# Key pages behind the second half of a projection tile, each quad loaded by two queues, and one weight tile ahead of the index pages

## The chip, the core and the metric

The kernel runs on one core of one Trainium2 chip. The metric is the device time of one execution in microseconds (us). The engines named below are TensorE (PE in the rows, PEld for its weight loads), VectorE (DVE), ScalarE (ACT), GpSimd (POOL) and SyncE (SP). SP and POOL issue the transfers that matter here: SP on queue q1, POOL on queue q0. Both queues are served by the core's 16 DMA engines.

## The reference

One inference step of a one-layer decoder, for a prompt group (16 meta tokens and 512 prompt tokens) and a sample group (8 sequences of 4 new tokens, each with 2048 past positions in 16 pages of 128). Cut to what matters:

```python
x <- LN1(alpha*x + 0.5*SwiGLU_1(x))
x <- LN2(alpha*x + Mix(x))
x <- LN3(alpha*x + 0.5*SwiGLU_2(x))

z = h @ w_in                    # q, k, v, indexer q, indexer key, head weights, rq, rk, rv, gate
s = einsum('bqhd,bld->bqhl', qi, ki) * IDX_DIM**-0.5
score = einsum('bqhl,bqh->bql', relu(s), wi) * IDX_HEADS**-0.5
_, idx = top_k(where(visible, score, -inf), topk)
logits = einsum('bqhd,bqkhd->bqhk', q, ks) * ATT_DIM**-0.5      # over the chosen keys alone
att = einsum('bqhk,bqkhd->bqhd', softmax(logits), vs)
```

For the sample group the keys, values and indexer keys of the past lie in pages that `page_table` names. The kernel does not gather single keys: it reads every past page, forms all 2048 logits of a sequence and masks those that the top-k did not choose. The second branch of Mix is a retention with rotary position and decay. All is 32-bit floating point.

## The kernel before, in words

The tokens (16 + 512 + 32 = 560) lie along the free dimension and the features along the 128 partitions. A weight tile `w_in[t]` is 128 x 1024 (512 KB) and gives 128 output columns for all 560 tokens. The input projection has 33 such tiles, numbered t = 0 to 32: indexer queries 0 to 3, indexer key and head weights 4, q 5 to 8, k 9 to 12, v 13 to 16, rq, rk, rv and gate from 17. The tiles pass through a ring of four weight slots (`w4`, slot t % 4). SP loads a slot when TensorE has released its last tile (`w_free0` to `w_free3`).

A tile from number 4 on (the "split" tiles, up to 24) is multiplied in three passes: ScalarE writes a high part of the weights (`high_mid`, line 1073), VectorE subtracts it from the weights and keeps the low part (`low_mid`, line 1408), and TensorE forms high x high, high x low and low x high (`split_half`, line 425). A half of a tile is 280 tokens, thus 8 x 3 = 24 matmuls of 280 columns; a tile has two halves.

Two stretches of the program bear on the change.

**Tiles 4 to 8 and the prompt's indexer scores.** TensorE makes split tile 5 + n and then the scores of prompt token tile n, for n = 0 to 3, head by head (lines 576 to 591). ScalarE's order there (lines 1099 to 1112) is: empty the tile's result to `z`, make the high part of the tile two further on, then eight ReLUs of scores. So the high part of tile 7 stands ahead of the ReLUs of scores 0, and TensorE goes on with a third head only when a ReLU has released a score bank. SP, in the same stretch, loads tiles 0 to 8 into the slots and also the indexer pages of the last two sequences of the sample group (pair 3 of 4), 2 x 16 pages of 64 x 128, one DMA each, the page number read into a register before each. POOL loads the other three pairs.

**Tiles 9 to 24 and the sample group's logits.** These 16 tiles (lines 621 to 643) each carry two "key quads". A quad is page `quad` of a group of four for four sequences, thus four pages of 256 KB; TensorE multiplies each by the queries of its sequence (line 641, `ps<-dring` in the rows). The pages lie in eight slots of `kv` (in `dring`): slots 0 to 3 hold the quad of a tile's first half, slots 4 to 7 that of its second half. A slot has a semaphore for "arrived" (`k_in0` to `k_in7`) and one for "free" (`kv_free0` to `kv_free7`). SP loads all four pages of the first quads and one weight tile per projection tile (lines 343 to 345), and POOL all four pages of the second quads (lines 1777 to 1783).

While this runs VectorE searches the 256 largest scores of each sample query by rounds of `max` and `match_replace` (lines 488 to 494, then those of the prompt), with the low parts of the tiles between them at places that a table sets (`SAMPLE_LOWS`).

The order of the work is written by hand on each engine; there is no planner. The lines that set it around the change:

```python
for t in range(FIRST):                         # SP; FIRST = 9
    weight(t % 4, w_in[t])
    if t in (6, 8):
        index_pages(sp, 3, ((t - 6) // 2,))
...
for n in range(16):                            # SP
    weight((FIRST + n + 2) % 4, w_in[FIRST + n + 2])
    key_quads(sp, n // 8, n % 8 // 2, 2 * (n % 2), kvf if n else [None] * 4)
...
for quad in (1, 3):                            # POOL
    key_quads(pool, g, i + (g == 0), quad, kvf)
```

## Time and profile before

| | us |
|---|---|
| median of 3 runs | 1416.47 (1414.91 to 1416.91) |
| the profiled execution, its own time | 1412.8 |
| its span, first to last instruction | 1411.1 |
| TensorE busy in the span | 1337.9 (95%) |
| VectorE, ScalarE, GpSimd busy | 582.6, 449.4, 185.5 |
| 16 DMA engines, mean rate over the span | 125 GB/s |
| the same between 591 and 630 us | 303 GB/s at a share of 0.91 |

The profile is read from the whole to the stretch. TensorE works nearly all the time, so its idle time, and the time that its matmuls take, make the span. The chain that ended last is 90% TensorE. The stretch of tiles 4 to 8 lies between 466 and 543 us, that of tiles 9 to 24 between 556 and 695 us. The granted clock of TensorE is 0.97 of full speed on the mean (2.4 GHz), with short stretches at half (1.2 GHz), three of them between 474 and 516 us. The DMA engines are little used over most of the span and nearly full in the second stretch.

### The profile page before, as it was taken

Reading aid. Unit: us, or ns where it says so; the run is one execution under the profiler, and the core shown is the slowest. Engines: PE = TensorE matmul, PEld = TensorE weight load, DVE = VectorE, ACT = ScalarE, POOL = GpSimd, SP = SyncE. Lnnn points to the kernel's source line nnn. Section 1 sums busy time; section 2 is a strip of 40 time slices with the busy share of each in tenths; the row PEclk is TensorE's granted clock in tenths of the full one; section 3 lists DMA queues with packets and bytes.
Section 4 is the critical chain, followed back from the end, with each engine's and each line's share of the span. In section 5 each row is a group of like instructions: output and inputs, shape, how many; then the busy total and the mean of one; then the engine's idle time right before and its main releaser. Section 6 shows DMA issues by size and latency. Waiting matters only on the chain.

```text
span 1411.1 us, 27203 instructions
## 1 busy us (share of the span) xinstructions
PE 1337.9 (95%) x10402; PEld 1206.5 (86%) x10402; DVE 582.6 (41%) x1134; ACT 449.4 (32%) x704; POOL 185.5 (13%) x250
## 2 busy tenths in 40 slices
PE   6999999999998699999999989998999999999994
PEld 6999999999997675989866665566999999999994
DVE  3332332322246234887581344437533333322236
ACT  3333333321234233223231414324522222221234
POOL 0000000023423200222470030003100000000020
PEclk9999999999999879999999989999999999999997
DMA  4222222223322321899856677501222222223221
GB/s 176 90 81 82 89 87 77 89 84 105 104 85 96 118 91 35 301 303 301 272 206 221 215 239 235 183 16 45 63 87 89 89 89 89 87 62 93 86 89 64
DMA packets 69463, 176.89 MB, mean 125 GB/s; under 512 B 9681, under 2 KB 13778, under 8 KB 69138
## 3 DMA queue, kind: packets, MB, share of 16 engines
q1 hardware_dynamic: 59090, 148.09, 32.9%
q0 software_dynamic: 9440, 24.18, 5.1%
q10 hardware_dynamic: 864, 3.73, 0.7%
q8 instruction: 40, 0.66, 0.2%
q14 instruction: 29, 0.24, 0.1%
HBM read 168.93 MB, written 7.02 MB: 125 GB/s over the span
## 4 chain that ended last, share of the span: by engine, by line
PE 90%; DVE 3%; ACT 2%; DMA 2%; issue 1%; SPq 1%; POOL 0%; ACTq 0%; POOLq 0%; DVEq 0%
PE ps L399 88%; PE ps L402 2%; DMA dring<-in_k_pool 1%; SPq L296 1%; DVE scr L1382 1%; ACT scr L954 1%; SPq L268 1%; ACT xbuf L954 1%; DMA wring<-in_wu 1%; DVE rbuf L1375 0%; ACT x_high L954 0%; DVE big L1375 0%; DVE rbuf L1387 0%; DMA wring<-in_w_in 0%; DVE big L1387 0%
## 5 line engine op out<-in xcount | busy, mean ns | idle before, releaser
L399 PE MATMUL ps<-x_high,w_high 128*128 128x280 f32 (+1 forms) x1536 | 450.8, 293 | 20.4 <-DVE x_low L1282 9.5
L399 PE MATMUL ps<-x_high,w_low 128*128 128x280 f32 (+1 forms) x1408 | 410.3, 291 | 0.0
L399 PE MATMUL ps<-x_low,w_high 128*128 128x280 f32 (+1 forms) x1408 | 410.0, 291 | 0.0
L1276 DVE TENSOR_TENSOR w_low<-wring,w_high 128x1024 fp32r<-128x1024 f32 (+1 forms) x136 | 168.8, 1243 | 492.0 <-ACT w_high L954 492.0
L399 PEld LDWEIGHTS ps<-x_high,w_high 128*128 128x128 f32 x1536 | 291.3, 190 | 25.3 <-issue 21.7
L954 ACT ACTIVATE w_high<-wring 128x1024 fp32r<-128x1024 f32 x144 | 148.7, 1035 | 447.0 <-PE ps L399 431.7
L399 PEld LDWEIGHTS ps<-x_low,w_high 128*128 128x128 f32 x1408 | 267.8, 190 | 0.0
L399 PEld LDWEIGHTS ps<-x_high,w_low 128*128 128x128 f32 x1408 | 267.3, 190 | 0.0
L399 PE MATMUL ps<-h_high,w_high 128*128 128x280 f32 (+1 forms) x704 | 204.5, 290 | 0.0
L399 PE MATMUL ps<-h_high,w_low 128*128 128x280 f32 (+1 forms) x704 | 203.8, 289 | 0.0
L399 PE MATMUL ps<-h_low,w_high 128*128 128x280 f32 (+1 forms) x704 | 203.6, 289 | 0.0
L399 PEld LDWEIGHTS ps<-h_low,w_high 128*128 128x128 f32 x704 | 132.4, 188 | 0.2
L399 PEld LDWEIGHTS ps<-h_high,w_high 128*128 128x128 f32 x704 | 132.3, 188 | 0.2
L399 PEld LDWEIGHTS ps<-h_high,w_low 128*128 128x128 f32 x704 | 132.3, 188 | 0.0
L399 PE MATMUL ps<-x_high,w_lowm 128*128 128x280 f32 x336 | 99.8, 297 | 0.0
L399 PE MATMUL ps<-xbuf,wring 128*128 128x280 f32 x384 | 95.3, 405 | 4.1 <-ACT xbuf L954 4.1
L399 PEld LDWEIGHTS ps<-xbuf,wring 128*128 128x128 f32 x384 | 72.7, 193 | 23.8 <-ACT xbuf L954 4.5
L954 ACT ACTIVATE scr<-ps 128x560 f32<-128x560 f32 (+12 forms) x144 | 72.7, 525 | 54.2 <-PE ps L402 30.9
L954 ACT ACTIVATE big<-ps 128x560 f32<-128x560 f32 (+2 forms) x47 | 29.8, 633 | 176.8 <-PE ps L399 173.1
L296 POOL DMA_DIRECT2D lg<-in_i_pool x64 | 33.2, 519 | 346.6 <-issue 346.6
L399 PEld LDWEIGHTS ps<-x_high,w_lowm 128*128 128x128 f32 x336 | 65.4, 195 | 0.0
L276 POOL DMA_DIRECT2D dring<-in_k_pool x64 | 35.1, 549 | 182.2 <-PE ps L399 170.2
(228 smaller groups left out, 1551.0 us busy)
## 6 DMA issues: line engine op xcount, KB each, us to landing
dring<-in_v_pool SPq DMA_DIRECT2D x128, 256.0 KB, 3.7
wring<-in_wg SPq DMA_DIRECT2D x44, 512.0 KB, 3.6
wring<-in_wu SPq DMA_DIRECT2D x44, 512.0 KB, 3.6
wring<-in_w_in SPq DMA_DIRECT2D x33, 512.0 KB, 4.5
wring<-in_wd SPq DMA_DIRECT2D x32, 512.0 KB, 3.5
dring<-in_k_pool POOLq DMA_DIRECT2D x64, 256.0 KB, 4.4
dring<-in_k_pool SPq DMA_DIRECT2D x64, 256.0 KB, 4.2
wring<-in_wd SPq DMA_DIRECT2D x16, 384.0 KB, 3.1
```

What stands on the lines that cost most here:

```text
L268: return eng.value_load(pt[0:1, bass.ds(at, 1)], min_val=0, max_val=k_pool.shape[0] - 1)
L276: eng.dma_start(kv[:, s0 + b4, :], pool[bass.ds(pg, 1)].rearrange("a p n -> (a p) n")) \
L296: eng.dma_start(kis[pr // 2][64 * b2:64 * b2 + 64, pr % 2, bass.ds(i * (4 * PAGE) + j * PAGE, PAGE)], i_pool[bass.ds(pg, 1)].rearrange("a ...
L399: return nc.tensor.matmul(out, lhs, rhs, start=start, stop=stop, **kw)
L402: return nc.tensor.transpose(out, in_, ident[k0:k1, k0:k1])
L954: return nc.scalar.activation(out, in_, func, **kw)
L1276: v.tensor_tensor(out[:, to, 0:n], w4[:, s, 0:n], high[:, to, 0:n].bitcast(F32), ALU.subtract) \
L1382: v.reciprocal(rstd[:, cols(a, m)], rstd[:, cols(a, m)]).then_inc(own.sem, 1)
```

## The change

In the weight loop of tiles 0 to 8, SP issues tile 7 ahead of the first 16 index pages and tile 8 ahead of the last 16. Before, tiles 7 and 8 both stood between the two.

In tiles 9 to 24 TensorE does both halves of a tile and then both quads. Before, a quad stood behind each half. The release of the weight slot moves with the second half and stands ahead of the quads.

Each quad is issued half by SP (its pages 0 and 1) and half by POOL (pages 2 and 3). The number of pages, the slots and the weight loads are the same.

```diff
-        def load_quad(eng, s0, ats, pool, free, arrived):
+        def load_quad(eng, s0, ats, pool, free, arrived, b4s=range(4)):
-            regs = [page_reg(eng, at) for at in ats]
-            for b4, pg in enumerate(regs):
+            regs = [page_reg(eng, ats[b4]) for b4 in b4s]
+            for b4, pg in zip(b4s, regs):
                 if free[b4] is not None:
                     eng.wait_ge(free[b4].sem, free[b4].up())
                 eng.dma_start(kv[:, s0 + b4, :], pool[bass.ds(pg, 1)].rearrange("a p n -> (a p) n")) \
                     .then_inc(sem(f"{arrived}{s0 + b4}"), 16)
...
             for t in range(FIRST):
                 weight(t % 4, w_in[t])
-                if t in (6, 8):
-                    index_pages(sp, 3, ((t - 6) // 2,))
+                if t >= 7:
+                    index_pages(sp, 3, (t - 7,))
...
-                key_quads(sp, n // 8, n % 8 // 2, 2 * (n % 2), kvf if n else [None] * 4)
+                for quad in (2 * (n % 2), 2 * (n % 2) + 1):
+                    key_quads(sp, n // 8, n % 8 // 2, quad, vf if n else [None] * 8, (0, 1))
...
+                        split_half(t, j, 0)
+                        split_half(t, j, 1).then_inc(sem(f"w_free{t % 4}"), 1)
                         for a in range(2):
-                            last = split_half(t, j, a)
-                            if a:
-                                last.then_inc(sem(f"w_free{t % 4}"), 1)
                             if j == 0 and a == 0:
                                 pe.wait_ge(sem("lg_done"), lgd.up())
                             quad = 2 * j + a
...
-            kvf = [Tally(sem(f"kv_free{4 + b4}")) for b4 in range(4)]
-            key_quads(pool, 0, 0, 1, [None] * 4)
-            key_quads(pool, 0, 0, 3, kvf)
+            kvf = [Tally(sem(f"kv_free{s}")) for s in range(8)]
+            for quad in range(4):
+                key_quads(pool, 0, 0, quad, kvf if quad > 1 else [None] * 8, (2, 3))
             for g in range(2):
                 with loop(pool, 4 - (g == 0), [(f, 2) for f in kvf]) as i:
-                    for quad in (1, 3):
-                        key_quads(pool, g, i + (g == 0), quad, kvf)
+                    for quad in range(4):
+                        key_quads(pool, g, i + (g == 0), quad, kvf, (2, 3))
```

SP, from the last weight load before the first index loop to the second loop's start. `wring<-in_w_in` is a weight tile, `big<-in_i_pool` an index page; the loop body runs four times. Before:

```order
L309 DMA wring<-in_w_in 128x1024 x7
L293 UNCONDITIONAL_BRANCH
L293 ISA
L268 TENSOR_LOAD pt
L268 ISA x2
L296 ISA
L296 DMA big<-in_i_pool 64x128
...
L293 COMPARE_AND_BRANCH
L309 DMA wring<-in_w_in 128x1024 x2
```

The change:

```order
L310 DMA wring<-in_w_in 128x1024 x8
L294 UNCONDITIONAL_BRANCH
L294 ISA
L268 TENSOR_LOAD pt
L268 ISA x2
L297 ISA
L297 DMA big<-in_i_pool 64x128
...
L294 COMPARE_AND_BRANCH
L310 DMA wring<-in_w_in 128x1024
```

The eighth weight load (tile 7) has moved from behind the loop of 16 pages to ahead of it.

TensorE, the end of tile 9 and the start of tile 10. `x_high`, `x_lowm` with `w_highg`, `w_lowm` are the three passes of a half, `ps<-dring` the pages of a quad (x16 is one quad, x32 two). Before:

```order
L399 MATMUL ps<-x_high,w_highg 128x280
L399 MATMUL ps<-x_lowm,w_highg 128x280
L399 MATMUL ps<-x_high,w_lowm 128x280
L399 MATMUL ps<-dring 32x128 x16
L625 REGISTER_ALU
L626 REGISTER_ALU
```

The change:

```order
L402 MATMUL ps<-x_lowm,w_highg 128x280
L402 MATMUL ps<-x_high,w_lowm 128x280
L634 ISA
L638 ISA
L402 MATMUL ps<-dring 32x128 x32
L628 REGISTER_ALU
L629 REGISTER_ALU
```

One run of pages stands at the tile's end instead of one behind each half.

SP, its loads for one projection tile, with the waits. `dring<-in_k_pool` is a page, `TENSOR_LOAD pt` the read of a page number. Before:

```order
L276 ISA [waits kv_free0]
L276 DMA dring<-in_k_pool 128x512
L276 ISA [waits kv_free1]
L276 DMA dring<-in_k_pool 128x512
L276 ISA [waits kv_free2]
L276 DMA dring<-in_k_pool 128x512
L276 ISA [waits kv_free3]
L276 DMA dring<-in_k_pool 128x512
L309 DMA wring<-in_w_in 128x1024 [waits w_free1]
```

The change:

```order
L276 ISA [waits kv_free1]
L276 DMA dring<-in_k_pool 128x512
L268 TENSOR_LOAD pt
L268 ISA x2
L268 TENSOR_LOAD pt
L268 ISA x2
L276 ISA [waits kv_free4]
L276 DMA dring<-in_k_pool 128x512
L276 ISA [waits kv_free5]
L276 DMA dring<-in_k_pool 128x512
L310 DMA wring<-in_w_in 128x1024 [waits w_free1]
```

SP now waits for slots 0, 1, 4 and 5, reads two page numbers between the pairs, and its weight load stands behind slots that are released at the tile's end. POOL has the same pattern with slots 2, 3, 6 and 7.

## Rows read from the trace of the kernel before

**Rows 1.** Page, part 1: busy us (share of the span) x instructions.
```profile
PE 1337.9 (95%) x10402; PEld 1206.5 (86%) x10402; DVE 582.6 (41%) x1134; ACT 449.4 (32%) x704; POOL 185.5 (13%) x250
```

**Rows 2.** TensorE's waits, whole span: total us, times, longest us.
```profile
PE ps L399 <- ACT scr L954: 16.1, 10, 9.2
...
PE ps L399 <- DMA dring<-in_k_pool: 1.2, 2, 0.9
```

**Rows 3.** Timeline, ScalarE, 460 to 508 us: start, us, instruction [idle before].
```profile
466.15 0.64 ACT L954 ACTIVATE big<-ps 128x560 f32<-128x560 f32 x1 [3.14 <-PE ps L399]
...
482.89 0.64 ACT L954 ACTIVATE big<-ps 128x560 f32<-128x560 f32 x1 [7.40 <-PE ps L399]
491.19 1.06 ACT L954 ACTIVATE w_highf<-wring 128x1024 fp32r<-128x1024 f32 x1 [7.67 <-DMA wring<-in_w_in]
...
506.13 1.05 ACT L954 ACTIVATE w_highf<-wring 128x1024 fp32r<-128x1024 f32 x1
```

**Rows 4.** Timeline, TensorE, 482 to 497 us.
```profile
482.78 0.52 PE L399 MATMUL ps<-scr,big 64*128 64x144 f32 x4
492.48 1.02 PE L399 MATMUL ps<-scr,big 64*128 64x144 f32 x4 [9.18 <-ACT scr L954]
```

**Rows 5.** Timeline, SP, 455 to 530 us.
```profile
454.82 7.88 SPq L309 DMA_DIRECT2D wring<-in_w_in  x3
463.95 23.34 SPq L296 DMA_DIRECT2D big<-in_i_pool  x16
487.62 0.82 SPq L309 DMA_DIRECT2D wring<-in_w_in  x2
489.45 22.08 SPq L296 DMA_DIRECT2D big<-in_i_pool  x16
```

**Rows 6.** Windows: stretch, us, busy by engine (x), PEclk, DMA share, GB/s.
```profile
485.00:502.00 17.00, 8.80 (x34) 7.94 (x35) 4.08 (x9) 3.17 (x9) 0.00 (x0) 0.50 0.26 83
...
509.00:516.00 7.00, 6.61 (x22) 5.04 (x23) 3.46 (x7) 2.33 (x6) 0.00 (x0) 0.52 0.47 148
...
591.00:630.00 39.00, 39.00 (x517) 35.61 (x505) 32.53 (x71) 8.68 (x12) 10.93 (x20) 1.00 0.91 303
```

**Rows 7.** Timeline, TensorE, 556 to 696 us: half, quad, half, and the stretch's ends.
```profile
556.48 0.39 PE L399 MATMUL ps<-x_high,w_highg 128*128 128x280 f32 x1 [0.93 <-ACT aux L954]
...
559.75 1.08 PE L399 MATMUL ps<-dring 128*32 128x128 f32 x32
560.77 0.40 PE L399 MATMUL ps<-x_high,w_highg 128*128 128x280 f32 x1
561.00 0.29 PE L399 MATMUL ps<-x_lowm,w_highg 128*128 128x280 f32 x1
...
563.83 0.29 PE L399 MATMUL ps<-x_high,w_lowm 128*128 128x280 f32 x1
564.05 1.08 PE L399 MATMUL ps<-dring 128*32 128x128 f32 x32
565.06 0.40 PE L399 MATMUL ps<-x_high,w_highg 128*128 128x280 f32 x1
...
695.49 4.04 PE L399 MATMUL ps<-xbuf,wring 128*128 128x280 f32 x16
```

**Rows 8.** By tile name, key pages' transfers: 380 to 760 us, then 573 to 690.
```profile
DMA to landing us min/median/max: 2.5/4.2/7.0
...
DMA to landing us min/median/max: 3.2/4.3/5.1
```

**Rows 9.** Timeline, SP and POOL: page issues, and POOL's index pages.
```profile
470.79 0.52 POOL L296 DMA_DIRECT2D big<-in_i_pool  x1 [0.76 <-issue]
...
560.99 1.88 SPq L276 DMA_DIRECT2D dring<-in_k_pool  x4
564.15 0.34 SPq L309 DMA_DIRECT2D wring<-in_w_in  x1
565.76 2.33 POOL L276 DMA_DIRECT2D dring<-in_k_pool  x4 [88.44 <-PE ps L399]
```

**Rows 10.** Chain that ended last, 555 to 575 us: start, us, what.
```profile
567.54 5.32 DMA dring<-in_k_pool
```

**Rows 11.** Timeline, VectorE, 545 to 735 us: a low part, and the work after the stretch.
```profile
565.90 1.23 DVE L1411 TENSOR_TENSOR w_lowm<-wring,w_highg 128x1024 fp32r<-128x1024 f32 x1 [1.37 <-ACT w_highg L954]
...
706.54 2.48 DVE L1543 TENSOR_TENSOR lg<-lg,ps 128x512 f32<-128x512 f32 x4 [13.50 <-PE ps L399]
```

More of the change, by code:

```diff
@@ L277, in load_quad, with key_quads @@
                     .then_inc(sem(f"{arrived}{s0 + b4}"), 16)
-        def key_quads(eng, g, c, quad, free):
-            load_quad(eng, 4 * (quad % 2), [c * 4 + (4 * g + b4) * NPAGE + quad for b4 in range(4)], k_pool, free, "k_in")
+        def key_quads(eng, g, c, quad, free, b4s):
+            s0 = 4 * (quad % 2)
+            load_quad(eng, s0, [c * 4 + (4 * g + b4) * NPAGE + quad for b4 in range(4)], k_pool, free[s0:s0 + 4], "k_in", b4s)
         def value_quad(eng, g, pg, free):
@@ L335, in _ @@
                 weight(t % 4, w_in[t])
-                if t in (6, 8):
-                    index_pages(sp, 3, ((t - 6) // 2,))
+                if t >= 7:
+                    index_pages(sp, 3, (t - 7,))
             sp.wait_ge(sem("z_done"), KW + 1)
             sp.dma_start(i_o, z[0:64, KW, :]).then_inc(sem("i_out"), 16)
-            kvf = [Tally(sem(f"kv_free{s}")) for s in range(4)]
+            vf = [Tally(sem(f"kv_free{s}")) for s in range(8)]
             for t in (FIRST, FIRST + 1):
@@ L344, in _ @@
                 weight((FIRST + n + 2) % 4, w_in[FIRST + n + 2])
-                key_quads(sp, n // 8, n % 8 // 2, 2 * (n % 2), kvf if n else [None] * 4)
-            vf = kvf + [Tally(sem(f"kv_free{s}"), NPAGE - 1) for s in range(4, 8)]
+                for quad in (2 * (n % 2), 2 * (n % 2) + 1):
+                    key_quads(sp, n // 8, n % 8 // 2, quad, vf if n else [None] * 8, (0, 1))
+            for f in vf:
+                f.n = NPAGE - 1
             for j in range(2, 4):
```

## The prediction

> **What bounds the kernel now.** I read the page first, then TensorE's waits, then the timelines of the two stretches that the change touches. TensorE is busy 1337.9 of 1411.1 us [rows 1], so a gain must come from its idle time or from matmuls that go faster. Its largest wait is on ScalarE: 16.1 us, of which one wait has 9.2; for key pages it waits 1.2 us in all [rows 2].
>
> The 9.2 us wait stands at 492.48: TensorE made the first heads of scores 0 at 482.78 and stood still for the ReLUs [rows 4]. ScalarE had emptied tile 5 at 482.89; then it sat idle for 7.67 us until a weight tile had landed, and made the high part of tile 7 at 491.19, ahead of its ReLUs [rows 3]. That weight tile was late because of SP's order: three weight tiles from 454.82, then 16 index pages from 463.95 for 23.34 us, and only then tiles 7 and 8, at 487.62 [rows 5]. So a transfer of 3.57 us (487.62 to 491.19) stood behind 23 us of issuing.
>
> Tiles 9 to 24 run from 556.48 to 695.49, 139.0 us or 8.69 a tile [rows 7]. There TensorE is busy 39.00 of 39.00 us at full clock, with the DMA engines at a share of 0.91 and 303 GB/s [rows 6]. TensorE is the bound, but the transfers have little to spare.
>
> **Part 1: tile 7 ahead of the index pages.** Tile 7 takes tile 3's slot, released about when ScalarE empties tile 3, at 466.15 [rows 3]. Tile 7 is issued then and lands near 469.8, long before 482.89. ScalarE's idle 7.67 us go, and with them that much of TensorE's wait: the rest of it (high part, low part, first ReLUs) stays. Gain 7.67 us.
>
> What is late next: SP's third weight issue was at 462.4 (454.82 + 7.88 - 0.33), so the 16 pages now start 3.8 us later, near 467.7, and tile 8 is issued at 491.4 (467.7 + 23.34 + 0.33). It lands at 495.0 by the 3.57 us above. ScalarE wants it where it makes the next high part, at 506.13 [rows 3], now 7.67 earlier, at 498.5. So 3.5 us are left and it costs nothing; were that cover gone, each us of lateness costs one. The last 16 pages end at 489.45 + 22.08 + 3.4 = 514.9 [rows 5]; the sample scores that read them are made just ahead of 556.48 [rows 7], also with the stretch 8 us earlier.
>
> The clock: it is at 0.50 of full (1.2 GHz) from 485 to 502, after the long wait, and at 0.52 from 509 to 516, where ScalarE did not wait for a weight [rows 6]. The second shows that short gaps between the heads suffice, so I expect the half-speed stretch to stay where tile 6 starts and take 0. Bounds: all 8.80 us of TensorE work in 485 to 502 at double speed give back 4.4 us; another stretch like 509 to 516 with 6.61 us of work costs 3.3.
>
> **Part 2: both quads behind the second half.** Back to back, the matmuls of a half start 0.129 us apart (561.00 to 563.83 in 22 steps). From a half to a quad takes 0.22, and the first matmul behind a quad 0.23; so a quad between two halves costs 0.09 + 0.10 = 0.19 us beside its own 1.01 (564.05 to 565.06) [rows 7]. One such pair of switches goes in each of 16 tiles: 3.1 us. A tile without a wait takes 2 x 4.29 = 8.58 before and 8.39 after. The 1.2 us of waits for pages [rows 2] are counted anew below, so without any wait the stretch is 139.0 - 3.1 - 1.2 = 134.7, a gain of 4.3.
>
> **Part 3: the refill.** A slot's time from release to next use hardly changes: 8.58 - 1.01 = 7.57 us before, 8.39 - 1.01 = 7.38 after. But before the two quads' refills were half a tile apart, four pages each; now all eight pages are released within 1.01 us. Taking the tile's end as 0, I bound the landing of the last page by issue and by volume.
>
> By issue: POOL starts its first page 0.70 us after a quad's end (565.06 to 565.76) and needs 0.58 for each [rows 7, 9]. Its first pair goes at -0.31 and +0.27; two page numbers follow at 0.76 each (its idle time between index pages [rows 9]), so the second pair goes near +2.4 and +2.95. With 3.2, 4.3 or 5.1 us to landing [rows 8], or the 5.32 of the chain [rows 10], the last page lands at 6.2, 7.3, 8.1 or 8.3. SP is earlier: 0.22 from the quad's end to its issue, 0.47 each [rows 7, 9].
>
> By volume: SP's first page goes at -0.79. A lone page lands after 2.5 us [rows 8], of which its own 262,144 bytes take 0.87 at 303 GB/s, so data flow from +0.84 on. Eight pages, 2.10 MB, take 6.92 us at 303 GB/s and land at 7.76: a wait of 0.38. At a share of 1.0 (303 / 0.91 = 333 GB/s) they land at 7.2: no wait. If the weight tile, issued behind SP's pages, gets its turns before POOL's last page, 2.62 MB have to pass: at 333 GB/s 7.87 us, landing at 8.8, a wait of 1.4.
>
> So the bounds are 0 and 1.4 us a tile. I take 0.38, by the rate that this stretch shows, between the two ends by issue (0 at the median, 0.7 to 0.9 at the longest landings). Tile 9 finds its pages loaded, so 15 refills: 5.7 us. Parts 2 and 3 together cost 1.4 us.
>
> The split between queues is weighed so: with q0 and q1 both in use the engines stood at 0.91 and 303 GB/s [rows 6], so the two queues share one resource. The Trainium skill (DMA: Bandwidth & Descriptors, "Issuing engines are not separate DMA queues") says that issuing from several engines only saves the time to start a transfer. That speaks against a gain from the halves. By it the sum is the volume's, as taken; a count by issue alone, at the median landing, would give 5.7 us less.
>
> Hidden at nothing: the weight tile behind the pages is used two tiles later; the low parts, 565.90 for a tile that starts 17.2 us after 556.48, have 6.5 us of slack, and VectorE sat idle 13.50 us before its first work behind the stretch [rows 7, 11]. The rotary table that POOL loads behind its last pages follows the same release as before.
>
> **The sum.** -7.7 - 4.3 + 5.7 = -6.3 us. Against the profiled execution's own 1412.8 (span 1411.1 and 1.7 around it) that is 1406.5; that execution is 3.7 under the median of the runs, 1416.47, so I predict 1410.2. I count 0.2% (2.8 us) as what a measurement can tell from no change.
>
> **Rivals.**
> *The transfers keep up* (no wait): for it the landing at 7.2 at full share, and the median by issue; against it 0.91 was reached with TensorE waiting hardly ever, so the higher share is not shown over a long stretch. -7.7 - 4.3 = -12.0, 1404.5. The skill's page named above ("Specifications") gives some 358 GB/s of memory bandwidth a core; as an estimate eight pages would land at 6.7 and this rival would hold. The trace shows 303 in the steady stretch.
> *The refill becomes the bound*: the weight tile's packets take turns with the last pages, 1.4 us a tile, 15 x 1.4 = 21: -7.7 - 4.3 + 21 = +9.0, 1425.5, slower. It decides from (7.7 + 4.3) / 15 = 0.80 us a tile. For it: share 0.91 already, SP's weight issue at a tile's end, POOL's slow second pair. Against it: SP's own queue has its pages ahead of the weight.
> *Part 1 doesn't free ScalarE*: tile 8 or the index pages, now 3.8 us later, take the wait over. With half of the 7.67 gone, -2.5, 1414.0. Against it the 3.5 us of slack.
>
> **How the numbers follow.** Forecast (0.2 to 0.6 us a tile) 0.50, for -9 to -3. No wait 0.22. A wait of 0.6 to 0.98 a tile, thus no change, 0.08. Refill-bound 0.12. Part 1 lost 0.08, of which 0.02 still faster and 0.06 no change. Faster 0.50 + 0.22 + 0.02 = 0.74, same 0.14, slower 0.12. The range goes from 1403 (no wait and some clock gained) to 1418.
>
> **What would show it.** Right: ScalarE's 7.67 us before the high part of tile 7 gone, tile 6's scores some 7.7 us earlier, waits `ps L399 <- DMA dring` near 6 us with one a tile before the second quad, the stretch of 16 tiles near 140 us. Wrong: page waits over 12 us or near 0; a new wait for tile 8; half-speed rows inside tiles 9 to 24; the gain of the first stretch missing behind 700 us.

## The result and the profile after

The changed kernel takes 1424.74 us (median of 6 runs, 1422.17 to 1430.57); the kernel before, in the same sitting, 1415.69 (6 runs, 1413.02 to 1422.71). The ratio is 1.0057, with a 95% interval of 1.0031 to 1.0082 (it is estimated from all the runs and is not the quotient of these two medians): slower by 8 to 9 us, where 6 us faster was forecast. The profiled execution took 1425.31 us, with a span of 1423.6.

The page's part 1 and TensorE's waits over the whole span (total us, times, longest us) answer to [rows 1, 2]:

```profile
PE 1340.0 (94%) x10402; PEld 1210.5 (85%) x10402; DVE 582.3 (41%) x1134; ACT 449.6 (32%) x704; POOL 185.4 (13%) x250
```

```profile
PE ps L402 <- DMA dring<-in_k_pool: 19.6, 11, 3.4
PE ps L402 <- ACT scr L956: 8.6, 10, 1.4
```

The wait on ScalarE fell from 16.1 to 8.6 us, and its 9.2 us piece is gone; the wait for key pages rose from 1.2 to 19.6 us. These two lines hold most of the story, and the rest of this section reads it stretch by stretch.

**The first stretch gave what was forecast.** ScalarE's timeline, 464 to 500 us, answers to [rows 3]: the high part of tile 7 follows the emptying of tile 5 with no idle time, and so does that of tile 8.

```profile
483.88 0.64 ACT L956 ACTIVATE big<-ps 128x560 f32<-128x560 f32 x1 [7.43 <-PE ps L402]
484.41 1.05 ACT L956 ACTIVATE w_highf<-wring 128x1024 fp32r<-128x1024 f32 x1
...
498.06 0.64 ACT L956 ACTIVATE big<-ps 128x560 f32<-128x560 f32 x1 [7.75 <-PE ps L402]
498.60 1.05 ACT L956 ACTIVATE w_highf<-wring 128x1024 fp32r<-128x1024 f32 x1
```

SP's timeline, 445 to 530 us, answers to [rows 5]: four weight tiles, 16 pages, tile 8, 16 pages.

```profile
455.80 11.65 SPq L310 DMA_DIRECT2D wring<-in_w_in  x4
468.70 23.43 SPq L297 DMA_DIRECT2D big<-in_i_pool  x16
492.35 0.41 SPq L310 DMA_DIRECT2D wring<-in_w_in  x1
493.77 21.80 SPq L297 DMA_DIRECT2D big<-in_i_pool  x16
```

**Tiles 9 to 24 lost more.** TensorE's timeline, 548 to 708 us, answers to [rows 7]; the first tile, one with a long wait, and the end of the stretch:

```profile
548.08 0.39 PE L402 MATMUL ps<-x_high,w_highg 128*128 128x280 f32 x1 [0.93 <-ACT aux L956]
...
554.46 1.95 PE L402 MATMUL ps<-dring 128*32 128x128 f32 x64
556.34 0.40 PE L402 MATMUL ps<-x_high,w_highg 128*128 128x280 f32 x1
...
562.73 1.08 PE L402 MATMUL ps<-dring 128*32 128x128 f32 x32
566.50 1.08 PE L402 MATMUL ps<-dring 128*32 128x128 f32 x32 [2.68 <-DMA dring<-in_k_pool]
567.51 0.40 PE L402 MATMUL ps<-x_high,w_highg 128*128 128x280 f32 x1
...
705.42 2.86 PE L402 MATMUL ps<-xbuf,wring 128*128 128x280 f32 x11
```

The stretch begins at 548.08, 8.40 us earlier than before, and takes 157.3 us (548.08 to 705.42) against 139.0. A tile without a wait takes 8.26 us (548.08 to 556.34). The wait always stands ahead of the second quad, and its length alternates at first: 2.68, 0.71, 3.38, 0.63, 1.71, 0 us in tiles 10 to 15; near the end none follows 2.45 and 2.83. A long wait itself sets the two quads apart, so the slots of the next refill are released apart, and the next wait is short. What ended the one at 566.50 is in the chain of waits (start, us, what): a page that POOL had issued at 559.15 and that took 7.21 us to land. Two rows of POOL's timeline show its two pairs for that tile, the second 2.2 us behind the tile's end at 556.34.

```profile
559.15 7.21 DMA dring<-in_k_pool
```

```profile
556.25 1.14 POOL L276 DMA_DIRECT2D dring<-in_k_pool  x2 [78.05 <-PE ps L402]
558.55 1.14 POOL L276 DMA_DIRECT2D dring<-in_k_pool  x2 [1.16 <-issue]
```

The windows (stretch, us, busy by engine, PEclk, DMA share, GB/s) answer to [rows 6], the key pages' transfers by tile name, 573 to 690 us, to [rows 8]. The first row below is of the kernel before, for the same window of time, which lies inside tiles 9 to 24 in both kernels; the other three are of the changed one. The changed kernel's share is 0.78 where 0.90 stood, and its longest landing 8.3 us where 5.1 stood. The last two rows show the clock at 0.50 (1.2 GHz) behind two waits, of 2.45 and 2.83 us, while TensorE was busy all the time.

```profile
573.00:680.00 107.00, 106.07 (x1389) 97.26 (x1390) 86.02 (x211) 31.17 (x44) 27.31 (x50) 1.00 0.90 302
```

```profile
573.00:680.00 107.00, 92.93 (x1222) 86.75 (x1221) 77.74 (x195) 27.11 (x37) 24.04 (x44) 0.98 0.78 271
674.60:677.90 3.30, 3.30 (x15) 3.30 (x15) 3.27 (x12) 0.00 (x0) 1.09 (x2) 0.50 0.72 251
695.10:698.40 3.30, 3.30 (x33) 2.92 (x23) 3.04 (x10) 0.00 (x0) 1.09 (x2) 0.50 0.66 227
```

```profile
DMA to landing us min/median/max: 2.5/4.3/8.3
```

The spans' difference of 12.5 us is made up of -8.4 (tile 9 earlier), +19.6 (waits for pages), +3.1 (at half clock: the halves of two tiles, 674.50 to 682.42 and 696.07 to 703.53, take 7.92 and 7.46 us where 548.08 to 554.46, 6.38, is usual, and a quad 1.55 for 1.08), +2.6 behind the stretch (715.6 to 718.2), and a remainder of -4.4: the stretch without its waits and half clock, 134.6 us, against 139.0 before.

**How to see the cause.** The DMA view of 580 to 600 us cuts the 20 us into 40 slices: the first line is the engines' busy share in tenths, the second GB/s. The changed kernel, then the kernel before:

```profile
DMA  6777899753689999910579987798843100379997
GB/s 221 172 193 246 295 373 402 311 238 156 148 188 369 303 397 369 373 49 25 152 238 344 352 270 229 217 246 320 361 197 123 66 33 0 86 254 389 377 360 287
```

```profile
DMA  9789899799899978889888899799799778896899
GB/s 287 274 287 352 311 250 303 274 381 311 328 377 336 311 295 320 303 250 287 279 234 283 332 377 283 283 303 320 320 401 295 262 287 344 266 258 242 332 315 385
```

Before, no slice falls under 0.6. After, the engines work at up to 402 GB/s and then stand nearly still around each tile's end (slices at 588.5 to 589.5 and at 595 to 597): all eight slots are then loaded, being read or only just released, so there is nothing yet to move. At 588.53, for one, the second quad's slots come free 4.5 us behind the first's (584.07), whose refill was issued from 584.30 on and is done.

### The profile page after: what moved, and what is told of

Same layout as the page of the kernel before. It is cut to its first block, busy times and chain, and to the rows that moved or that the text cites. A ratio compares the mean times of both kernels' runs of the same rounds, so it can differ in the third digit from the quotient of the medians.

```text
span 1423.6 us, 27203 instructions
## 1 busy us (share of the span) xinstructions
PE 1340.0 (94%) x10402; PEld 1210.5 (85%) x10402; DVE 582.3 (41%) x1134; ACT 449.6 (32%) x704; POOL 185.4 (13%) x250
## 4 chain that ended last, share of the span: by engine, by line
PE 87%; DMA 4%; DVE 3%; ACT 2%; issue 2%; POOLq 0%; POOL 0%; SPq 0%; ACTq 0%; DVEq 0%
PE ps L402 85%; DMA dring<-in_k_pool 3%; PE ps L405 2%; ACT scr L956 1%; DVE scr L1384 1%; ACT xbuf L956 1%; DMA wring<-in_wu 1%; DVE rbuf L1377 0%; ACT x_high L956 0%; DVE big L1377 0%; POOLq L268 0%; DVE rbuf L1389 0%; DMA dring<-in_v_pool 0%; DVE big L1389 0%; POOL dring L276 0%
## 5 line engine op out<-in xcount | busy, mean ns | idle before, releaser
L402 PE MATMUL ps<-x_high,w_high 128*128 128x280 f32 (+1 forms) x1536 | 452.6, 295 | 19.6 <-DVE x_low L1284 9.4
```

Of the source, the lines that this page charges most:

```text
L402: return nc.tensor.matmul(out, lhs, rhs, start=start, stop=stop, **kw)
```

## The experiments

Four theories stand in the expectations. A: the weight tile's packets take turns with POOL's last pages. B: the second pairs are issued late, since two page numbers are read between the pairs. C: two quads released together, eight pages at once, leave the engines idle and then overfull. D: the split of a quad between two queues is what hurts. (Single expectations use the letters B and C for something else and say so there.) The working theory at the start was A, the rival of the prediction that had the right size. At the end, what the loss hangs on is the joined release itself (e5). It costs time by B and by C, which overlap: the reads taken away alone end 10.5 of the 19.6 us of waits (e3), the releases set apart alone 15.0 (e17), both with the weight moved 19.4 (e19). A is a smaller part.

One table first. "Tile" is the length of tiles 9 to 24 over 16, "waits" TensorE's waits for key pages in them, "share" the DMA share of 573 to 680 us, "idle" the tile's length times (1 - share). Ratios are to the kernel before, with 95% intervals. The runs come from several sittings, in which the kernel before had medians of 1415.2 to 1417.1 us, and each ratio is to that of its own sitting; between rows of different sittings the ratios compare better than the medians. All kernels but the first contain part 1.

| kernel | median us | ratio (interval) | tile | waits | share | idle |
|---|---|---|---|---|---|---|
| before | 1415.69 | 1 | 8.69 | 1.2 | 0.90 | 0.9 |
| changed | 1424.74 | 1.0057 (1.0031 to 1.0082) | 9.83 | 19.6 | 0.78 | 2.2 |
| e1, part 1 alone | 1408.52 | 0.9948 (0.9923 to 0.9973) | 8.75 | 2.1 | 0.90 | 0.9 |
| e20, part 1 again | 1406.85 | 0.9939 (0.9917 to 0.9961) | 8.76 | 2.3 | 0.91 | 0.8 |
| e5, old order, halves | 1410.15 | 0.9944 (0.9922 to 0.9967) | 8.98 | 5.3 | 0.85 | 1.3 |
| e4, joined, whole quads | 1429.45 | 1.0087 (1.0055 to 1.0118) | 10.00 | 20.8 | 0.76 | 2.4 |
| e3, POOL's numbers ahead | 1409.42 | 0.9950 (0.9931 to 0.9968) | 9.00 | 9.1 | 0.85 | 1.3 |
| e10, SP's ahead too | 1417.49 | 1.0012 (0.9993 to 1.0031) | 9.30 | 13.2 | 0.81 | 1.8 |
| e18, e10 with weight behind reads | 1410.90 | 0.9964 (0.9950 to 0.9978) | 8.97 | 8.5 | 0.84 | 1.4 |
| e2, weight behind all landings | 1428.25 | 1.0079 (1.0053 to 1.0106) | 9.75 | 19.9 | 0.77 | 2.2 |
| e12, e10 with weight late | 1420.76 | 1.0054 (1.0034 to 1.0075) | 9.61 | 17.8 | 0.76 | 2.3 |
| e13, weight late alone | 1421.02 | 1.0030 (1.0013 to 1.0047) | 9.69 | 17.2 | 0.76 | 2.3 |
| e14, e4 with weight late | 1413.79 | 0.9986 (0.9969 to 1.0004) | 9.28 | 11.3 | 0.86 | 1.3 |
| e9, weight in front | 1419.48 | 1.0014 (0.9995 to 1.0034) | 9.41 | 13.5 | 0.83 | 1.6 |
| e11, e10 with weight in front | 1418.74 | 1.0023 (0.9999 to 1.0048) | 9.54 | 15.8 | 0.81 | 1.8 |
| e15, pages on SP, weights on POOL | 1418.14 | 1.0022 (1.0002 to 1.0042) | 9.56 | 15.1 | 0.85 | 1.4 |
| e16, e15 with weight in the middle | 1424.92 | 1.0065 (1.0047 to 1.0083) | 9.87 | 20.6 | 0.79 | 2.1 |
| e17, releases 2.7 us apart | 1411.33 | 0.9975 (0.9958 to 0.9991) | 8.95 | 4.6 | 0.87 | 1.2 |
| e19, e17 and e18 together | 1406.26 | 0.9937 (0.9918 to 0.9955) | 8.63 | 0.2 | 0.90 | 0.9 |

For e2, e12 and e13 the waits take in 2.8 to 8.0 us that the trace puts down to "issue" and that end in the same way, ahead of a quad. Tile times share is 7.3 to 8.1 us in every row: what the engines have to move is the same, and a longer tile is one in which they stand still longer.

### The parts of the change taken apart

Part 1 alone, in the kernel before:

```
                 weight(t % 4, w_in[t])
-                if t in (6, 8):
-                    index_pages(sp, 3, ((t - 6) // 2,))
+                if t >= 7:
+                    index_pages(sp, 3, (t - 7,))
```

> The kernel before with part 1 alone (weight tiles 7 and 8 ahead of the index pages). In the changed kernel tile 9 starts 8.4 us earlier (548.08 against 556.48). Theory A (part 1 is a gain of its own, all of the loss is the key pages'): the stretch of tiles 9 to 24 takes 139 us as before and the kernel is 8.4 us faster than before, about 1407. Rival (part of the gain is lost later: behind the stretch the changed kernel lost another 2.6 us, which may be part 1's): 5 to 6 us faster, with the 2.6 us behind 690 us here too.

Measured: 1408.52 us, 8.6 less than before, the stretch 140.0 us and 714.7 us behind it. Part 1 is a gain of its own, all of it kept. The same kernel once more, beside the last two of this list:

> Part 1 alone once more, on the same chip as the two runs above: 8.6 us faster than before the last time, 1408.5. Expected 7 to 10 us faster than before; it is the version to keep if neither of the two is faster than it by 3 us.

Measured: 1406.85, 8.4 less.

The changed kernel with TensorE's old order, the quads still split between the queues:

```
-                        split_half(t, j, 0)
-                        split_half(t, j, 1).then_inc(sem(f"w_free{t % 4}"), 1)
                         for a in range(2):
+                            last = split_half(t, j, a)
+                            if a:
+                                last.then_inc(sem(f"w_free{t % 4}"), 1)
```

> The changed kernel with TensorE's old order (one quad behind each half), but each quad still issued half by each queue, with part 1. Pages of one quad are released every 4.3 us, so the reads of two page numbers (1.3 to 1.5 us) are done before the next release. Theory B (late issue behind reads, which only the joined quads cause): waits for key pages 1 to 4 us, tiles 9 to 24 in 139 to 142 us, 1406 to 1410. Theory D (quads shared by two queues land later in any order): waits above 8 us, 1415 or more.

Measured: 1410.15, waits 5.3 us, a little above what theory B gave and far under D. Splitting the quads costs 3.6 us of the stretch against e1 (143.6 to 140.0); in the whole time the ratios of the two, 0.9944 and 0.9948, can't be told apart. Joining them, the only difference between this kernel and the changed one, costs 13.7 us of the stretch (143.6 to 157.3) and 14.6 in the medians: that the joined order causes the loss is shown here.

The changed kernel's order with whole quads:

```
-                for quad in (2 * (n % 2), 2 * (n % 2) + 1):
-                    key_quads(sp, n // 8, n % 8 // 2, quad, vf if n else [None] * 8, (0, 1))
+                key_quads(sp, n // 8, n % 8 // 2, 2 * (n % 2), vf if n else [None] * 8, range(4))
...
```

> The changed kernel with both quads behind the second half, but each quad issued whole by one queue, as before: SP the four pages of the first, POOL the four of the second (its page numbers are read ahead of the release). POOL's last page goes near +2.4 us, about as in the changed kernel. Theory D (the split by halves is what hurts, since POOL has to read numbers and wait twice in a tile): landing times fall back to a median of 4.2 us, waits for key pages to under 4 us, 15 to 20 us faster than the changed kernel. Theory A or C (the weight tile's turns, or all eight pages released together): waits stay above 12 us and the time within 8 us of the changed kernel's.

Measured: 1429.45, waits 20.8 us. The split is not the cause; theory D falls. The Trainium skill (DMA: Bandwidth & Descriptors, "Issuing engines are not separate DMA queues") says that transfers started by several engines interleave on the same DMA engines, and the runs agree in that the split wins nothing: split or whole, 1424.7 and 1429.5 in the joined order, 1410.2 and 1408.5 in the old one.

### The issue of the second pairs

POOL reads the four numbers of a tile, then issues (`ats` holds the slots and places of both pairs):

```
+            regs = [page_reg(eng, at) for _, at in ats]
+            for (s, _), pg in zip(ats, regs):
+                if free[s] is not None:
+                    eng.wait_ge(free[s].sem, free[s].up())
+                eng.dma_start(kv[:, s, :], k_pool[bass.ds(pg, 1)]...
```

> The changed kernel; SP unchanged, POOL reads the four page numbers of a tile ahead of its first pair, so nothing but the release stands ahead of the second pair: it goes near +0.9 and +1.4 us behind a tile's end instead of +2.2 and +2.8. Theory B (the second pair is issued too late): each last page lands about 1.4 us earlier, the mean wait of 1.31 us falls to 0.2 or less, waits for key pages 0 to 5 us, and the kernel is 15 to 20 us faster than the changed one. Theory A (the weight tile's turns) or C (eight pages at once are too much): landing times stretch by what the issue gained, waits fall by less than a third, to 13 us or more, and the time by less than 7 us.

Measured: 1409.42, waits 9.1 us, so 15.3 us won by an edit that moves no byte. POOL's timeline shows the second pair (at 584.42 and 593.75) 0.75 and 0.83 us behind the end of the second quad at 583.67 and 592.92, where the changed kernel had up to 2.2. Theory B holds for half of the waits; the result lies between its forecast (0 to 5 us of waits) and that of A and C (13 or more).

> The kernel with POOL's page numbers read ahead (which took the waits from 19.6 to 9.1 us), and now SP's as well: in the changed kernel SP too reads two numbers between its pairs (576.05 to 577.55) and issues its second pair at +1.03 behind a quad that ended at 576.67, where 0.22 would do. Theory B (issue): SP's second pair goes up to 0.8 us earlier, the weight tile behind it also; the waits fall to 3 to 6 us and the time by 3 to 6 us against the kernel with POOL's alone (1409.4). Theory A or C (packets shared with the weight tile, volume): waits stay at 8 to 11 us, time the same within 3 us.

The same edit on SP. Measured: 1417.49, waits 13.2 us: 8 us slower than e3, which neither theory had expected. SP's timelines show what else moved. The weight tile stands right behind SP's pages, so it went forward with them. Behind the end of the second quad it was issued at +1.42 in e3 (594.34 against 592.92), level with POOL's last page; in e10 at +1.09 (593.26 against 592.17), ahead of POOL's last page, which goes 0.59 behind the start of its pair (593.59, +1.42). SP in e3, SP in e10, POOL in e10:

```profile
591.29 3.01 SPq L276 DMA_DIRECT2D dring<-in_k_pool  x4
594.34 0.44 SPq L319 DMA_DIRECT2D wring<-in_w_in  x1
```

```profile
590.79 2.42 SPq L291 DMA_DIRECT2D dring<-in_k_pool  x4
593.26 0.43 SPq L319 DMA_DIRECT2D wring<-in_w_in  x1
```

```profile
593.00 1.14 POOL L291 DMA_DIRECT2D dring<-in_k_pool  x2 [0.50 <-issue]
```

These 0.33 us are little, and e3 has tiles with the weight at +1.1 too (584.82 against 583.67) beside tiles with it at +2.2 (613.16 against 610.94), so the rows alone don't explain the 8 us. Whether the weight's place matters at all is told by moving the weight issue alone, behind the reads of the next tile's numbers (`key_tile` reads the numbers, issues the weight, then the pages):

```
-                weight((FIRST + n + 2) % 4, w_in[FIRST + n + 2])
-                key_tile(sp, n // 8, n % 8 // 2, n % 2, vf if n else [None] * 8, (0, 1))
+                key_tile(sp, n // 8, n % 8 // 2, n % 2, vf if n else [None] * 8, (0, 1), tile_weight)
```

> All page numbers of a tile read ahead on both queues (1417.5, where POOL's alone came to 1409.4), with one thing moved: SP reads the four numbers of the next tile between its pages and the next weight issue, so the weight goes some 2.4 us later, behind POOL's last page. Theory A as the smaller cause beside the idle engines (the weight's turns made the difference of 8 us between those two): waits fall from 13.3 to 9 us or less, 1407 to 1411. If the weight's place had nothing to do with it: 1415 to 1420.

Measured: 1410.90, waits 8.5 us. The weight is now issued 2.3 us behind the last of SP's pages, and 6.6 of the 8 us are back. So the weight tile's place is a cause, of some 5 us in the stretch (148.8 to 143.5). Its issue, TensorE's waits and the window of 573 to 680 us in e18:

```profile
591.89 1.89 SPq L293 DMA_DIRECT2D dring<-in_k_pool  x4
596.07 0.34 SPq L321 DMA_DIRECT2D wring<-in_w_in  x1
```

```profile
PE ps L414 <- DMA dring<-in_k_pool: 8.5, 11, 1.4
```

```profile
573.00:680.00 107.00, 100.79 (x1344) 94.70 (x1336) 84.43 (x213) 30.66 (x42) 26.22 (x48) 1.00 0.84 294
```

### The weight tile's place

Late, behind the landing of all pages:

```
+                for s in range(8 if n else 0):
+                    sp.wait_ge(sem(f"k_in{s}"), 16 * n)
                 weight((FIRST + n + 2) % 4, w_in[FIRST + n + 2])
```

> The changed kernel; SP issues each weight tile of the stretch only when the eight key pages of the tile before it have landed, so that no weight packet can stand between POOL's last pages. Theory A (the weight tile takes turns with POOL's second pair): the last page lands at about 7 us behind a tile's end instead of up to 8.3 us later than its issue, waits for key pages fall from 19.6 to under 6 us, the two pieces of half clock go, and the kernel is 14 to 19 us faster than the changed one, near 1407. Rival B (POOL issues its second pair too late, or eight pages at once are too much for the engines): the waits stay at 13 to 20 us and the time within 5 us of the changed kernel's 1424.7. Rival C (the weight tile, now late, runs into the next pages): waits for pages as now, spread over the first quad too.

Measured: 1428.25, with waits ahead of the first quads too. It tells little of theory A, since it pushed the pages: SP issued the weight at 593.66 and then had two numbers to read, so its pages began at 595.32, 2.05 us behind the end of the first quad (592.19 and 1.08). Rival C as written there (the late weight runs into the next pages; not theory C) is what happened. The next two tried the other side, the weight in front, behind a wait for the running tile's second half and with the numbers read before:

```
+                    late = free[(FIRST + n + 3) % 4]
+                    sp.wait_ge(late.sem, late.n + 1)
```

> The changed kernel; SP waits with each weight tile until the second half of the running tile is done, so that the weight goes about 2 us ahead of the tile's end, in front of the key pages and not between the last of them, while the engines are near idle. Page numbers of the first pair are read ahead of that wait, those of the second stay where they are. The late weight tiles of the run before came out behind SP's next pages and pushed these; this one tells the weight's turns apart from that. Theory A (the weight's turns stretch the landing of POOL's second pair): waits for key pages fall from 19.6 to 5 to 10 us, no half clock in the stretch, 1407 to 1414. Theory B (the issue of the second pairs behind page-number reads is the whole of it): waits stay at 14 us or more, 1419 to 1425.

> Both together: page numbers of a tile read ahead of its first pair on both queues, and the weight tile in front of the pages. If the late issue and the weight's turns are the two causes, waits for key pages fall under 3 us, tiles 9 to 24 take 135 to 138 us, and the kernel comes to 1401 to 1405, faster than the kernel before and than part 1 alone. If eight pages released together are too much by themselves (2.10 MB at 303 GB/s in 7.4 us), waits stay at 0.4 us a tile, 6 us or more, and it stands at 1406 to 1410, no better than part 1 alone.

Measured: 1419.48 and 1418.74, waits 13.5 and 15.8 us. In front the weight's bytes go ahead of all eight pages, and the median landing of a page (573 to 680 us) rose from 4.4 us in the changed kernel to 5.7 and 5.8; e11 came out 14 us above the one of its forecasts and 9 above the other.

Then late again, with the numbers read ahead of the wait and the weight behind SP's second pair (in e14, with whole quads, behind SP's four pages):

```
+                        for s in (4, 5):
+                            sp.wait_ge(sem(f"k_in{s}"), 16 * n)
```

> The changed kernel with all page numbers of a tile read ahead on both queues, and each weight tile issued when SP's second pair of pages has landed (some 5 to 6 us behind a tile's end), so that its packets fall into the stretch around the next tile's end in which the engines are near idle, behind the pages and ahead of the next ones. Unlike the first run with late weight tiles, the page numbers are read ahead of this wait, so SP's next pages go as soon as their slots are released. What the runs so far say: the same pages and weight tiles take some 7.6 us of full DMA share a tile in all versions, and the joined release leaves the engines idle for 1.4 to 2.2 us a tile. Theory A (the weight tile's packets among the last pages, idle engines behind them): waits for key pages fall to 0 to 5 us, tiles 9 to 24 take 135 to 140 us, 1400 to 1405. Theory C (eight pages released together land too late by themselves, 2.10 MB at 303 GB/s): waits stay at 6 us or more and the time at 1408 or more.

> The changed kernel with the weight tile in the idle stretch as above, and nothing else: both queues still read two page numbers between their pairs. It tells what the weight's turns alone cost where the second pairs are late. Theory A: waits fall from 19.6 to 8 us or less and the time to 1408 to 1412. Theory B (the late second pairs are the larger part): waits stay at 12 us or more, 1416 or more.

> The changed kernel with each quad whole on one queue and the weight tile issued when SP's four pages have landed. With whole quads alone the waits were 20.8 us, as large as with halves: the split was not the cause. Theory A (the weight tile's packets stand between POOL's four pages, which are issued behind SP's four and the weight): waits fall to 3 to 9 us, 1402 to 1410. Theory C (all eight pages released together): waits stay at 14 us or more, 1418 or more.

Measured: 1420.76, 1421.02 and 1413.79. In the two with halves the waits stayed near the 19.6 us (17.8 and 17.2), as A's rivals had forecast, since SP's pages land last of all in a burst: in e12 the weight was issued at 613.09, when all was landed, and from 612 to 614 us the engines stood nearly still. These are windows of e12, first a burst, then the stretch between two bursts:

```profile
606.00:611.50 5.50, 5.50 (x48) 5.34 (x46) 4.45 (x10) 0.00 (x0) 0.95 (x2) 1.00 1.03 400
...
612.00:614.00 2.00, 1.43 (x54) 1.13 (x44) 0.74 (x1) 1.16 (x2) 0.68 (x2) 1.00 0.03 10
```

400 GB/s and 10: what theory C says, in two rows. With whole quads SP's pages land first, the weight goes out in good time, and the waits fall from 20.8 to 11.3, the one run of the three that came to neither theory's number.

To move the weight with no page behind it, SP issued all eight pages and POOL the weights, at the end of the second half or behind the second quad:

```
+            for n in range(16):                                     # POOL
+                t = FIRST + n + 2
+                if n:                                               # e16 alone
+                    pool.wait_ge(sem("kv_free4"), n)
+                pool.wait_ge(*mid_free(t - 4))
+                pool.dma_start(w4[:, t % 4, :], w_in[t]).then_inc(sem("wp_in"), 16)
...
```

> The changed kernel with the queues' work shared otherwise: SP issues all eight key pages of a tile in order (numbers read ahead), POOL issues the weight tiles of the stretch, each as soon as its slot is free, which is at the end of a tile's second half, 2 us ahead of the tile's end. No page stands behind a weight issue or behind number reads, and the weight's packets fall into the stretch around the tile's end in which the engines are near idle. Theory A (the weight's turns among the last pages cost the waits): waits for key pages 0 to 5 us, tiles 9 to 24 in 135 to 140 us, 1400 to 1405. Theory C (the joined release leaves the engines idle for about 2 us a tile, and what they have to move takes 7.4 to 8.0 us of full share, wherever the weight stands): waits 8 us or more, 1408 or more.

> The kernel just named with one thing moved: POOL issues each weight tile when the second quad has been read (about 0.7 us behind the tile's end), so that its packets take turns with the pages. Theory A: waits 1.0 us a tile larger than there, 10 to 16 us on the time. Theory C: the engines are idle as long in both, time within 4 us of it.

Measured: 1418.14 and 1424.92, waits 15.1 and 20.6 us. In e15 no weight stands among a tile's last pages, and the waits stay at 15.1, far from A's 0 to 5. Nor is POOL's slower issue of pages needed for them: here SP issues all eight. But the weight now goes ahead of the pages, as in e9 and e11, so 15.1 is not the price of the joined release alone; the 8.5 of e18 come nearer to it. Moving the weight between the pages costs another 5.0 us of the stretch (157.9 to 152.9), between the two forecasts and close to what e18 showed. TensorE's waits, e15 and then e16:

```profile
PE ps L407 <- DMA dring<-in_k_pool: 15.1, 12, 3.0
```

```profile
PE ps L407 <- DMA dring<-in_k_pool: 20.6, 17, 1.9
```

The Trainium skill (DMA: Bandwidth & Descriptors, "Queues, rings and completion order") says that each DMA engine takes packets in turn from the queues that have work. The turns themselves show in no run here; e15 and e16 agree in that a weight tile from the other queue, put between the pages, lengthens the stretch, by 0.3 us a refill (5.0 over 15).

### The distance of the releases

The changed kernel with the first quad in the middle of the second half:

```
-                        split_half(t, j, 1).then_inc(sem(f"w_free{t % 4}"), 1)
+                        split_half(t, j, 1, range(KT // 2))
+                        quad_scores(0)
+                        split_half(t, j, 1, range(KT // 2, KT)).then_inc(sem(f"w_free{t % 4}"), 1)
+                        last = quad_scores(1)
```

> The changed kernel with the first quad moved into the middle of the second half (behind 12 of its 24 matmuls), the second behind it as now: the two releases stand 2.7 us apart, where they are 1.0 apart in the changed kernel and 4.3 in the old order, and one switch pair a tile comes back (3 us in all). Issue code as in the changed kernel. Theory C (joined releases leave the engines idle): between the two, waits 8 to 14 us and 1412 to 1419. Theory B (only the reads of two numbers between the pairs, 1.3 to 1.5 us, which 2.7 us hide): waits as in the old order with halves (5.3 us), 1408 to 1411.

Measured: 1411.33, waits 4.6 us, 13.4 less than the changed kernel in the median. The issue code is the changed kernel's; moving the two releases from 1.0 to 2.7 us apart took away 15 of the 19.6 us. This is the number that theory B had given, not C's 8 to 14: 2.7 us are enough both for the reads and for the engines to have work. So this run alone doesn't part B from C. e18 and the next run do.

With the issue of e18 added (numbers ahead, weight behind the reads):

> The first quad in the middle of the second half (releases 2.7 us apart: waits 4.8, 1411.3) and the issue as in the run above, page numbers ahead on both queues and the weight behind the reads. Theory C with the late issue as an added cause: waits fall to 0 to 3 us, tiles 9 to 24 in 138.5 to 141 us, 1406 to 1409, level with part 1 alone. If the issue does nothing once the releases stand apart: 1410 to 1413.

Measured: 1406.26, waits 0.2 us, tiles 9 to 24 in 138.0. From e18 it differs in TensorE's order alone: the same issue, no reads between the pairs, the weight in the same place, and the releases 2.7 us apart instead of 1.0. Waits fell from 8.5 to 0.2 us, the stretch from 143.5 to 138.0 and the median, in one sitting, from 1410.90 to 1406.26. That is theory C with B and the weight's place held still, and worth some 5 us. TensorE's waits, the window of 573 to 680 us and the DMA slices of 580 to 600 us:

```profile
PE ps L414 <- DMA dring<-in_k_pool: 0.2, 1, 0.2
```

```profile
573.00:680.00 107.00, 106.73 (x1385) 97.89 (x1376) 87.98 (x225) 31.59 (x45) 27.48 (x51) 1.00 0.90 307
```

```profile
DMA  3896998999999968738899999999999598265999
GB/s 127 209 262 197 410 299 315 377 356 397 422 402 369 217 197 328 320 156 143 250 320 332 418 389 340 401 254 320 332 385 324 209 393 352 107 61 193 402 401 451
```

No slice falls to 0 or 0.1 any more. So with the releases apart the issue still mattered (4.6 to 0.2 us of waits). The version to keep is part 1 alone or this one: both beat both kernels, and 1406.3 and 1406.9 can't be told apart.

## Why the prediction was wrong, step by step

**Part 1** (forecast 7.67): held, but for the clock. Tile 9 starts 8.40 us earlier. Tile 8, forecast to be issued at 491.4 and wanted at 498.5, was issued at 492.35 and used at 498.60 without a wait. The clock was taken at 0. It was not: the half-speed stretch behind the long wait got shorter (0.80 in the first window below where 0.50 stood in [rows 6]). The second window holds later work than before, as the work came 8 us earlier; its counterpart still dipped, to 0.65 from 503 to 506 us and 0.78 from 506 to 509. In the profiled executions of kernels with part 1, whose program is the same up to here, tile 9 starts between 5.6 us (e4, granted clock 0.80 in 480 to 515 us) and 10.3 us earlier (e14, 0.90), so the agreement to 0.7 us is in part luck:

```profile
485.00:502.00 17.00, 13.10 (x69) 11.36 (x70) 6.22 (x12) 5.11 (x14) 0.00 (x0) 0.80 0.18 53
509.00:516.00 7.00, 6.21 (x37) 4.50 (x36) 1.91 (x4) 2.51 (x5) 0.00 (x0) 1.00 0.08 23
```

**Part 2** (forecast 134.7 us without waits): held. 157.3 less 19.6 of waits and 3.1 at half clock is 134.6; tile 9, without a wait, took 8.26, forecast 8.39.

**Part 3** (forecast 0.38 us a refill): this step failed. Measured 1.31 (19.6 / 15), and 0.2 more by half clock behind two of the waits, which no term held. Three things in it:

- "I take 0.38, by the rate that this stretch shows" [rows 6]: 303 GB/s is what the engines give when two releases stand 4.3 us apart and one quad's pages flow while the other's slots are read. Joined, the same engines move up to 400 GB/s and then nothing. A mean rate was carried over to another pattern of releases. e18 and e19 show it: the same bytes and the same issue, releases 1.0 and 2.7 us apart, waits 8.5 and 0.2.
- The count by issue put POOL's second pair at +2.4 and +2.95; it stood at +2.2 and +2.8 (558.55 and 559.15 against 556.34). But it let these pages land in 3.2 to 5.3 us, as pages did before [rows 8, 10]; the last took 7.21, with SP's pages and the weight tile under way beside it. e3 prices the late issue: 13.4 us of the stretch (157.3 to 143.9).
- The two counts, by issue and by volume, were laid beside each other as if only one would bind. They add: the page issued 2.8 us behind the end of tile 9 took 7.21 us and landed at +10.0, beyond the far ends of both counts (8.3 and 8.8).

**The rivals.** *The refill becomes the bound* came true in size: 1.31 us a tile for its 1.4, and 9 us slower in the medians for its +9.0. That is luck in good part: its 1.4 was to come in every tile, and the 1.31 is the mean of waits from 0 to 3.38. It had been given 0.12, held down by "SP's own queue has its pages ahead of the weight": the pages that came late were POOL's. Its mechanism, the weight tile's turns, is the smaller part, 5 us in e10 against e18 and in e15 against e16. *The transfers keep up* fell. With it fell the estimate from the 358 GB/s of the Trainium skill (DMA: Bandwidth & Descriptors, "Specifications"): bursts went to 400 GB/s, above that figure, so here the measurement decides, and the pages were late all the same. *Part 1 doesn't free ScalarE* fell.

**What is left open.** Joined at best (e18) 8.5 us of waits remained. That more slots would end them wasn't tried. Behind the stretch the profiled executions took 714.7 to 721.6 us, with nearly the same waits of TensorE. The clock goes with it: e1 took 714.7 us at a mean granted clock of 0.98, with TensorE busy 676.6, and e9 721.6 at 0.96, with TensorE busy 684.6 on the same 4912 matmuls. What sets that clock was not looked for, and by it and by the start of tile 9 single profiled times differ by some us whatever the change. Why e3, with POOL's numbers alone ahead, is as fast as e18, and why e14 lies between the theories, was not settled.

## What to carry to other kernels

When slots are refilled by transfers that take most of the time, ask of a reorder what the release times become, not only how much there is to load: two buffers released together leave the engines idle where two released apart keep them busy, and here 15 us of waits hung on a distance of 1.0 or 2.7 us with the issue as it was, and 8 with the better issue. Take a transfer rate only from a stretch with the same pattern of releases, and landing times only from pages with the same neighbours. Read the numbers that a transfer needs ahead of the release that it waits for, and put large transfers that nobody waits for behind the small ones that somebody does, by their place in the order rather than by a wait on the same engine.

## What the runs showed that was not expected

- The engines' rate: 400 GB/s for 5.5 us at a share of 1.03 (e12), where a steady stretch with a share of 0.90 had 302. The prediction had worked out 333 GB/s for full share.
- A faster issue made a kernel slower: with SP's numbers read ahead, its weight tile goes sooner behind its pages, and the median rose by 8 us (e3 to e10); 6.6 came back when the weight was issued later (e18).
- The clock fell to 1.2 GHz behind two waits of 2.45 and 2.83 us in the changed kernel, and not behind those of 2.68 us (at 566.50) and 3.38 us (at 587.52).
